# Heads in pairs, a prompt projection in three passes, and a last expert that norms its own rows

### What is the reference?

```python
def encoder_trunk(x, ...):                       # called for the prompt and for the sample
    h = rms_norm(x, norm_mix_g)
    q, k, v, u = split(h @ w_in, [512, 1024, 1536])      # u: 1536 columns
    attn = dilated_attention_mixture(q * 64 ** -0.5, k, v)   # 8 heads of 64, ALiBi, 3 windows
    hy = hyena_operator(u, ...)                              # short conv, two long convolutions
    mixed = concat([rms_norm(attn, attn_out_g), rms_norm(hy, hyena_out_g)])
    x = x + mixed @ w_out
    x = x + expert_choice_ffn(rms_norm(x, norm_ffn_g), ...)
    return rms_norm(x, final_g)

def expert_choice_ffn(x, w_router, w_gate, w_up, w_down):   # 16 experts, 2816 hidden columns
    gates, idx = top_k(softmax(x @ w_router).T, 2 * N // 16)  # 32 prompt rows, 64 sample rows each
    # for each expert:
    hdn = silu(x[ids] @ w_gate) * (x[ids] @ w_up)
    out[ids] += (hdn @ w_down) * gate
```

### Which lines change?

Attention: all four loops (TensorE, VectorE, and what they wait for) go by pairs of heads: both scores of a pair, the products with V of the pair two before, then the transposes of the pair before. Projection: the prompt's activations are split into a high and a low part like the sample's, and the prompt tile is computed in the same three passes from the split weights; `w_low` of the first two weight tiles moves ahead. End: the six tiles of `y_rows` are loaded, their squares summed and their rows normed and stored while the last expert still runs, without the last expert's part; its 96 rows are gathered a second time from `y_rows`, the gated result is added on chip, squared, normed and scattered straight into the outputs, after the six early stores have landed. Cut to its core:

```diff
 def project_prompt(r):
-    pe.wait_ge(w_raw_in[r % W_RAW], 16 * (r // W_RAW + 1))
+    pe.wait_ge(w_lo, r + 1)
     for k in range(KD):
-        mm = pe.matmul(bank[2 * (r % 2) + 1][:, 0:L_PROMPT], w_raw[r % W_RAW][:, k, :], hT_prompt[:, k, :],
-                       start=(k == 0), stop=(k == KD - 1))
+        for n, (w_part, h_part) in enumerate(((0, 0), (0, 1), (1, 0))):
+            mm = pe.matmul(bank[2 * (r % 2) + 1][:, 0:L_PROMPT], w_parts[r % 2][w_part][:, k, :],
+                           hT_prompt[h_part][:, k, :],
+                           start=(k == 0 and n == 0), stop=(k == KD - 1 and n == 2))
...
-            for s in range(2, UNITS + 3):
-                if s < UNITS:
-                    scores(s)
-                if 2 <= s < UNITS + 2:
-                    turn_probs(s - 2)
-                if s >= 3:
-                    times_v(s - 3)
+            for pair in range(1, PAIRS + 2):
+                if pair < PAIRS:
+                    scores(2 * pair)
+                    scores(2 * pair + 1)
+                if pair >= 2:
+                    times_v(2 * pair - 4)
+                    times_v(2 * pair - 3)
+                if pair <= PAIRS:
+                    turn_probs(2 * pair - 2)
+                    turn_probs(2 * pair - 1)
...
 @block.sync
             for n in range(start + (EXPERTS - 2) * UNITS_PER_EXPERT, ALL_UNITS):
                 sp.wait_ge(lo_done, raw_before(n) + 1)
                 load_unit(n, *unit_at(n))
+                i = n - FIRST_Y_LOAD                       # ALL_UNITS - 12
+                if 0 <= i < TILES:
+                    if i == 0:
+                        sp.wait_ge(scattered, 16 * (EXPERTS - 1))
+                    sp.dma_start(yfin[:, i, :], y_dram[i * P:(i + 1) * P, :]).then_inc(yfin_in[i], 16)
...
+            for n in range(POOL_ROWS):                     # 3
+                sp.wait_ge(fin_row_dve, n + 1)
+                store_rows(POOL_ROWS + n)
+                sp.wait_ge(fin_row_pool, n + 1)
+                store_rows(n)
...
 @block.tensor
+            def multiply_last(n, c, count):                # the last unit: one half of the columns after the other
+                w_hi, w_lo = (by_rows(sp_unit[n % SPLIT_RING][half], "d", c) for half in range(2))
+                pe.wait_ge(lo_done, count + 1)
+                for half in range(2):
+                    for j in range(2):
+                        mm = three_passes(bank[4 + half][0:SLOTS, :], hsT[0][:, j, :], hsT[1][:, j, :], ...)
+                    mm.then_inc(half_mm, 1)
...
 @block.scalar   (in the last expert, behind hi_part(n + SPLIT_RING, e))
+                            i_row = e * UNITS_PER_EXPERT + n + SPLIT_RING - FIRST_Y_SQUARE if last else -1
+                            if 0 <= i_row < TILES:
+                                act.wait_ge(yfin_in[i_row], 16)
+                                square_sum(yfin[:, i_row, :], N_FIN + i_row, fin_junk)
...
                             gate_silu(after)
+                            if last and after == CHUNKS - 1:
+                                take_root(16, N_FIN, TILES)
...
-            act.wait_ge(scattered, 16 * EXPERTS)
-            act.wait_ge(gathered, 16 * (EXPERTS + 1))
-            for i in range(TILES):
-                act.wait_ge(yfin_in[i], 16)
-                square_sum(yfin[:, i, :], N_FIN + i, xreg[:, 0:W].bitcast(BF16))
-                take_root(16 + i, N_FIN + i, 1)
+            act.wait_ge(fin_rinv, 1)
+            for i in range(POOL_ROWS):
+                act.activation(yfin[:, i, :], yfin[:, i, :], ACT.Copy,
+                               scale=rinv[:, N_FIN + i:N_FIN + i + 1]).then_inc(fin_scaled, 1)
+            for half in range(2):
+                act.wait_ge(ysc_done, 2 * EXPERTS + 1 + half)
+                act.wait_ge(ssq_done, N_LAST + half)
+                act.activation(fin_junk[0:SLOTS, half * W:(half + 1) * W], ysc[:, half * W:(half + 1) * W], ACT.Square,
+                               accum_out=ssq[0:SLOTS, N_LAST + half:N_LAST + half + 1]).then_inc(ssq_done, 1)
+            act.wait_ge(msq_done, 18)
+            act.activation(root[0:SLOTS, N_LAST:N_LAST + 1], msq[0:SLOTS, N_LAST + 1:N_LAST + 2],
+                           ACT.Sqrt).then_inc(root_done, 1)
...
 @block.vector
+            for pair in range(1, PAIRS + 2):               # in place of the loop by single heads
+                if pair < PAIRS:
+                    bias_scores(2 * pair)
+                    bias_scores(2 * pair + 1)
+                if pair <= PAIRS:
+                    copy_probs(2 * pair - 2)
+                    copy_probs(2 * pair - 1)
+                if pair >= 2 and (2 * pair - 3) % HEADS == HEADS - 1:
+                    attention_row((2 * pair - 3) // HEADS)
...
-            for i in range(TILES):
-                mean_square(N_FIN + i, 1, D, N_FIN + i + 1)
-                inverse_root(16 + i, N_FIN + i, 1)
-                normed(yfin[:, i, :], yfin[:, i, :], N_FIN + i, gbc[:, :], fin_row)
+            for i in range(POOL_ROWS + 1, TILES):          # row tile 3 is normed inside the last expert
+                final_row(i)
+            dve.wait_ge(gate_set, EXPERTS)
+            dve.wait_ge(y_rows_in, 16)
+            for half in range(2):
+                dve.wait_ge(half_mm, half + 1)
+                dve.scalar_tensor_tensor(ysc[:, half * W:(half + 1) * W], bank[4 + half][0:SLOTS, :], gate_now,
+                                         xg[:, half * W:(half + 1) * W], ALU.mult, ALU.add).then_inc(ysc_done, 1)
...
+            dve.wait_ge(root_done, 17)
+            step(dve.reciprocal(rinv[0:SLOTS, a:b], root[0:SLOTS, a:b]))
+            dve.scalar_tensor_tensor(ysc, ysc, rinv[0:SLOTS, a:b], gbc[0:SLOTS, :],
+                                     ALU.mult, ALU.mult).then_inc(last_rows, 1)
...
 @block.gpsimd   (after the loop over the first 15 experts)
+            pool.tensor_copy(gate_now, gateT[:, EXPERTS - 1:EXPERTS]).then_inc(gate_set, 1)
+            pool.wait_ge(gathered, 16 * EXPERTS)
+            pool.wait_ge(xe_mm, 2 * EXPERTS + 2)
+            pool.indirect_dma_start(xg, None, y_dram, bass.IndirectOffsetOnAxis(ap=idx_gather, axis=0),
+                                    bounds_check=last_row).then_inc(y_rows_in, 16)
+            for i in range(POOL_ROWS):
+                pool.wait_ge(fin_scaled, i + 1)
+                pool.tensor_tensor(yfin[:, i, :], yfin[:, i, :], gbc[:, :], ALU.mult).then_inc(fin_row_pool, 1)
+            pool.wait_ge(early_out, 16 * TILES)
+            pool.wait_ge(last_rows, 1)
+            pool.indirect_dma_start(out_sample[0], bass.IndirectOffsetOnAxis(ap=idx_last[0:CAP_SAMPLE, 0:1], axis=0),
+                                    ysc[0:CAP_SAMPLE, :], None, bounds_check=last_sample).then_inc(out_done, 16)
+            pool.indirect_dma_start(out_prompt[0], bass.IndirectOffsetOnAxis(ap=idx_last[0:CAP_PROMPT, 1:2], axis=0),
+                                    ysc[CAP_SAMPLE:SLOTS, :], None, bounds_check=last_prompt).then_inc(out_done, 16)
+            pool.wait_ge(out_done, 32)
```

More of the change, by code:

```diff
@@ L134, in encoder @@
         h_split = [region("h_high", 24, 16, F32R), region("h_low", 0, 16, F32R)]
+        hp_split = [region("h_prompt_high", 40, 8, F32R), region("h_prompt_low", 16, 8, F32R)]
         w_in_split = region("w_in_split", 88, 16, F32R)
@@ L148, in encoder @@
         gbc = sb("gbc", [P, D])
[L149 to L152, removed]
+        ssq = sb("ssq", [P, 32])
+        msq = sb("msq", [P, 32])
+        root = sb("root", [P, 32])
+        rinv = sb("rinv", [P, 32])
         negmax = sb("negmax", [P, TILES * HEADS])
@@ L171, in encoder @@
         x_early = view(breg, 36, (TILES, D))
-        hT_prompt = view(hreg, 16, (KD, L_PROMPT))
+        hT_prompt = [reg[:, :].rearrange("p (k t) -> p k t", k=KD) for reg in hp_split]
         hT_sample = [reg[:, :].rearrange("p (k t) -> p k t", k=KD) for reg in h_split]
@@ L254, in encoder @@
         idxf = view(breg, 94, (SLOTS,), EXPERTS)
-        idxT = view(xreg, 21.5, (EXPERTS + 1,), SLOTS).bitcast(U32)
+        idxT = view(xreg, 21.5, (EXPERTS,), SLOTS).bitcast(U32)
+        idx_last = view(xreg, 23, (2,), CAP_SAMPLE).bitcast(U32)
         gateT = view(xreg, 22, (EXPERTS,), SLOTS)
@@ L260, in encoder @@
         yfin = view(hreg, 0, (TILES, D))
+        fin_junk = view(breg, 88, (W,)).bitcast(BF16)
         bank = [ctx.enter_context(nc.psum_tensor(f"bank{i}", [P, 512], F32)) for i in range(8)]
@@ L302, in encoder @@
         yfin_in = [sem(f"yfin_in{i}") for i in range(TILES)]
-        fin_row, out_done = sem("fin_row"), sem("out_done")
-        N_X, N_MIX, N_HY, N_FFN, N_FIN = 0, 6, 12, 18, 24
+        fin_rinv, fin_row_dve, fin_row_pool = (sem(n) for n in ("fin_rinv", "fin_row_dve", "fin_row_pool"))
+        half_mm, y_rows_in, last_rows = (sem(n) for n in ("last_half_mm", "y_rows_in", "last_rows"))
+        fin_scaled = sem("fin_scaled")
+        early_out, out_done = sem("early_out"), sem("out_done")
```

(101 more changed lines are left out.)

### What does the profiler show before the change?

The page is one execution under the profiler, slowest core; times in us unless marked ns, Lnnn a source line. Parts: engine busy times, 40 slices in busy tenths (PEclk is TensorE's granted clock), DMA queues, the critical chain, the costliest instruction groups (busy, mean ns, idle before and its releaser), DMA issues.

```text
span 2220.6 us, 26707 instructions
## 1 busy us (share of the span) xinstructions
PE 2105.2 (95%) x9684; PEld 1504.6 (68%) x9684; DVE 1686.7 (76%) x1386; ACT 1280.9 (58%) x1092; POOL 176.3 (8%) x117
## 2 busy tenths in 40 slices
PE   6999999896967999999999999999999999999994
PEld 5876786332855777777777777777777777777773
DVE  3345434869355888888888888888888888888885
ACT  3233221112224777777777777777777777777774
POOL 0000000314020010110101001010010101101010
PEclk9999998898978999999999999999999999999997
DMA  6110412001368899999999999999999999999993
GB/s 195 58 38 1 133 52 77 0 28 40 141 232 281 310 367 382 374 371 384 366 382 371 369 386 367 385 369 377 380 369 386 366 379 374 373 384 368 382 360 121
DMA packets 300901, 614.99 MB, mean 277 GB/s; under 512 B 18232, under 2 KB 79032, under 8 KB 300730
## 3 DMA queue, kind: packets, MB, share of 16 engines
q1 hardware_dynamic: 297162, 601.44, 74.8%
q0 software_dynamic: 3696, 12.98, 2.5%
HBM read 598.65 MB, written 15.73 MB: 277 GB/s over the span
## 4 chain that ended last, share of the span: by engine, by line
PE 91%; DVE 6%; DMA 1%; issue 1%; ACT 1%; SPq 0%; POOL 0%; DVEq 0%; POOLq 0%; ACTq 0%
PE bank L821 22%; PE bank L819 22%; PE bank L820 22%; PE bank L555 6%; PE bank L565 4%; PE bank L750 3%; PE bank L591 2%; DVE hreg L1334 2%; PE bank L708 2%; PE bank L610 2%; PE bank L847 1%; PE bank L600 1%; DVE areg L1184 1%; DVE wreg L1334 1%; PE bank L691 1%
## 5 line engine op out<-in xcount | busy, mean ns | idle before, releaser
L1492 DVE TENSOR_TENSOR split_ring<-breg,split_ring 128x2048 fp32r<-128x2048 f32 x522 | 1195.2, 2290 | 195.5 <-ACT split_ring L1080 195.5
L1080 ACT CAST split_ring<-breg 128x2048 fp32r<-128x2048 f32 x525 | 1004.3, 1913 | 405.2 <-PE bank L821 402.1
L819 PE MATMUL bank<-split_ring,xe_split 128*96 128x512 f32 (+1 forms) x1536 | 582.6, 379 | 1.6 <-DVE xe_split L1503 1.6
L821 PE MATMUL bank<-split_ring,xe_split 128*96 128x512 f32 (+1 forms) x1536 | 578.6, 377 | 0.0
L820 PE MATMUL bank<-split_ring,xe_split 128*96 128x512 f32 (+1 forms) x1536 | 574.5, 374 | 0.0
L821 PEld LDWEIGHTS bank<-split_ring,xe_split 128*96 128x96 f32 x1536 | 247.9, 161 | 90.6
L820 PEld LDWEIGHTS bank<-split_ring,xe_split 128*96 128x96 f32 x1536 | 249.1, 162 | 86.1
L819 PEld LDWEIGHTS bank<-split_ring,xe_split 128*96 128x96 f32 x1536 | 248.5, 162 | 85.7 <-DVE xe_split L1503 1.9
L819 PE MATMUL bank<-split_ring,ht_split 128*96 128x512 f32 x704 | 277.5, 394 | 0.8 <-DVE ht_split L1510 0.8
L821 PE MATMUL bank<-split_ring,ht_split 128*96 128x512 f32 x704 | 276.7, 393 | 0.0
L820 PE MATMUL bank<-split_ring,ht_split 128*96 128x512 f32 x704 | 276.0, 392 | 0.0
(11 more groups left out here) (192 smaller groups left out, 1723.0 us busy)
## 6 DMA issues: line engine op xcount, KB each, us to landing
breg<-in_w_up SPq DMA_DIRECT2D x176, 1024.0 KB, 7.3
breg<-in_w_gate SPq DMA_DIRECT2D x175, 1024.0 KB, 6.6
breg<-in_w_down SPq DMA_DIRECT2D x174, 1024.0 KB, 7.1
wreg<-in_w_in SPq DMA_DIRECT2D x24, 512.0 KB, 3.8
breg<-in_attn_bias SPq DMA_DIRECT2D x1, 3584.0 KB, 12.5
wreg<-in_w_out SPq DMA_DIRECT2D x3, 1024.0 KB, 7.2
y_rows<-xreg SPq DMA_DIRECT2D x6, 512.0 KB, 2.6
hreg<-y_rows SPq DMA_DIRECT2D x6, 512.0 KB, 6.5
```

Of the source, the lines that this page charges most:

```text
L819: pe.matmul(out, x_hi, w_hi, start=start, stop=False)
L821: return pe.matmul(out, x_lo, w_hi, start=False, stop=stop)
L1080: act.copy(sp_unit[n % SPLIT_RING][0], raw[slot]).then_inc(hi_done, 1)
L1492: dve.tensor_tensor(sp_unit[s][1], raw[later_place(n, e)[0]], sp_unit[s][0].bitcast(F32), ALU.subtract).then_inc(lo_done, 1)
```

### How fast was the old version?

| what | value |
|---|---|
| time, median of three runs | 2216.79 us (2216.62 to 2216.93) |
| the profiled execution: its own time, its span | 2222.85 us, 2220.6 us |
| busy: TensorE, VectorE, ScalarE, GpSimd | 2105.2, 1686.7, 1280.9, 176.3 us |
| chain that ended last, share by engine | TensorE 91%, VectorE 6% |
| granted TensorE clock, whole span (1.00 is 2.4 GHz) | 0.971 |
| 165 to 270 us (end of the attention, second projection): TensorE, VectorE, ScalarE busy | 103.99, 56.56, 32.18 of 105 us |
| 325 to 400 us: GpSimd, four operations on 128x512 | 5.98 us |
| 2100 to 2180 us (last expert): TensorE, VectorE, ScalarE busy, DMA share | 80.00, 69.71, 58.89 of 80 us, 0.82 |
| 2180 to 2221 us (end): TensorE, VectorE, ScalarE busy | 12.84, 17.94, 14.44 of 41 us |

### Did it help?

The kernel now needs 1.6% less time.

The changed kernel takes 2180.95 us (median of four runs, 2177.56 to 2186.76) against 2216.70 us before; the ratio is 0.9842, 95% interval 0.9818 to 0.9867. The profiled execution took 2183.69 us with a span of 2181.9 us, 38.7 us under the span before.

A forecast was written before the change was run, and what follows sets the result against it. TensorE was taken to bound the kernel at all three places; attention 17, projection 13 and end 10.5 us, less 2 us for starved TensorE, summed to 38.5 us saved, so 2178 us, range 2166 to 2191.

The forecast's parts named there:

- attention in pairs: Attention: pairing all heads hides half of the scores' 43 us, about 21 us; some comes back, so 17 us saved.
- prompt projection in three passes: Projection: 24 multiplications at 0.12 us, about 2.85 us, replace a 3.45 us prompt tile; 22 tiles save 13 us.
- first two tiles and start: Projection's start: the first two prompt tiles now wait for their split weights; nothing counted for them.
- tail behind the last product: Kernel end: scatters wait for three GpSimd rows at some 3 us each; 16.5 us remain of 27, 10.5 us saved.
- lost inside the experts: Last expert: squares that ScalarE takes on between the weight casts may starve TensorE for 2 us.
- The strongest way to slower: Attention: each pair's steps stay in series, about 8.5 us instead of 4.8; some 70 us lost, time near 2262 us.

### Why was the prediction right?

The forecast was 2178 us with a range of 2166 to 2191, a gain of 38.5 us; measured were 2180.95 us, 35.8 us under the median before, and in the two traces 38.7 us. The main cause of the gain is the attention in pairs of heads: two scores that lie on different halves of the 128 partitions run at the same time on TensorE. A pair's scores take 1.06 us; with both heads of a pair on the same 64 partitions and all else equal they take 1.91 us, and the whole kernel 2202.25 us. The mechanisms were right for attention, projection and tail. That the sums agree to 0.2 us is luck: the attention gave 3.7 us more than forecast, the experts lost 2.4 us more, and smaller misses make up the rest.

| term | forecast us | measured in the traces us |
|---|---|---|
| attention in pairs | 17 | 20.7 |
| prompt projection in three passes | 13 | 12.4 |
| first two tiles and start (within the spread of the runs) | 0 | 0.8 |
| tail behind the last product | 10.5 | 9.8 |
| lost inside the experts | -2 | -4.4 |
| output projection and routing | 0 | -0.6 |
| sum | 38.5 | 38.7 |

- **Attention, undersized.** The step was: half of the 43 us of scores is 21 us, of which some comes back because the exponentials and copies of a pair have to fit behind fewer TensorE pieces; 17 us. Almost nothing came back. The stage from the first scores to the last product with V took 104.5 us with single heads in the otherwise changed kernel and 83.8 us with pairs, 20.7 us less. (Before the change it took 105.1 us; the other 0.6 us are a prompt tile that lies in this stage.) Of the 20.7 us, 16.6 us are the overlap (the stage took 100.4 us in pairs with both heads on one half), and 4.1 us come from the grouping, which the forecast did not name. It held both in one price, since it halved the time of lone scores: a lone one takes 1.05 us, a second one behind it on the same partitions only 0.86 us more. The Trainium skill, page "TensorEngine Tiling (Array Packing)", section "Key Properties", says that different tiles of TensorE, each tied to its partitions, can run matmuls in parallel and that a change of the tiling mode drains TensorE; the 1.06 against 1.91 us agree with the first, and the 0.19 us that a score costs beyond 0.86 us when it stands alone fit the second, which no run here isolates.
- **The strongest way to slower did not happen.** It was that each pair's steps would stand in series at about 8.5 us instead of 4.8 us, and the time end near 2262 us; before the change two heads took 4.96 us, and with 70 us lost and 21.5 us gained elsewhere its own terms give 2265 us. A pair took 3.87 us, with TensorE without a gap in the sample heads: VectorE needs less than that for a pair (two biases of 0.69 and two copies of 0.69 us, and two short reads of 0.08 us, 2.9 us in all), and ScalarE too (two exponentials of 0.71 us and two short reads of 0.19 us, 1.8 us).
- **Projection, right.** The step was that 24 products of 256 columns at 0.12 us replace a prompt tile of 3.45 us. They take 2.87 us. At the same points of the work the kernel gained 5.1 us ahead of the attention's stage, 0.6 us for the one tile inside it and 6.7 us behind it, 12.4 us, against 22 times 0.58, 12.8 us.
- **Tail, right, and for the reason named.** The forecast was that the scatters wait for three rows multiplied on GpSimd at some 3 us each, so that 16.5 us of 27 us remain. The multiplications take 8.22 us, the last store behind them 3.49 us, then come the two scatters; from the end of the last product (2164.65 us) to the end of the span are 17.2 us, against 27.0 us before. The multiplications start at 2162.53 us, ahead of the last product's end, so the last expert's own result is not what the end waits for.
- **Last expert, right in kind, wrong in mechanism and size.** The step was that six square sums on ScalarE between the casts may starve TensorE for 2 us. The loss was 4.4 us, and the work is not its cause: with the same six squares five weight units later the experts take 1510.2 us, against 1514.9 us as changed and 1510.5 us before. In the changed kernel ScalarE, which works in order, waits 4.3 us for rows that are still landing beside a full stream of weights (396 GB/s; 13.4 us from issue to landing, 6.5 us in the tail before), and the casts stand behind those waits.
- **The end as a whole is a small part.** Tail and loss together are 5.4 us of the 38.7 us.

### What carries over to other kernels?

Two products over 64 partitions took 1.06 us together on different halves and 1.91 us on the same half: put them side by side, one on the lower and one on the upper 64 partitions, in different banks as here, and group the pieces on either side of them, since the grouping by itself gave another 4.1 us. What one sees at a single place in the old trace (here two scores that happened to be adjacent, at the price of one) could here be carried to all of them almost without a discount, the other engines' work per pair (2.9 and 1.8 us) being shorter than TensorE's 3.87 us. And when work is moved into a busy loop, place it by when its data land, not by when there is room: an in-order engine that waits for a load also holds up what stands behind it, here the casts, at 4.4 us.

### What did the runs show of the hardware?

**The clock of the convolution stage differs between executions, whatever the version.** From the last transpose of u to the last inverse transform the stage took 175.3 us before and 175.3 us after, 174.9 us with pairs on one half and 175.2 us with later squares, but 168.7 us with single heads and 169.1 us with only attention and projection changed, though none of these edits touches it. The windows of the changed kernel, and behind them those of the kernel with only attention and projection changed (us; busy time of TensorE's products, its weight loads, VectorE, ScalarE and GpSimd; granted clock, DMA share, GB/s):

```profile
331.00:341.00 10.00, 9.19 (x20) 3.78 (x19) 3.78 (x7) 0.48 (x1) 0.00 (x0) 0.77 0.73 285
341.00:351.00 10.00, 10.00 (x13) 3.67 (x13) 4.14 (x7) 0.00 (x0) 0.00 (x0) 0.55 0.00 0
```

```profile
331.00:341.00 10.00, 9.19 (x25) 3.99 (x24) 4.63 (x8) 0.48 (x1) 0.00 (x0) 1.00 0.83 325
341.00:351.00 10.00, 9.63 (x22) 3.87 (x22) 5.79 (x11) 2.26 (x5) 0.00 (x0) 1.00 0.00 1
```

The granted clock of TensorE (the third figure from the end) goes down from 2.4 GHz to 1.2 GHz in one execution and stays up in the other, on the same work: in both, TensorE had just stood idle for 0.81 us, around a VectorE step of 0.57 us (at 332.66 and at 333.64 us). Products of 0.86 us take 1.71 us until the clock is back, and the stage is 6 us longer. That is about the distance between the two groups of single runs, but only one execution of each kernel has a trace, and the stage is not the only cause: the traced execution with the squares later has the longer form and is yet the fastest of its four runs (2178.91 to 2182.42 us). What parts the others, some 3 us (as 2183.69 and 2186.76 us of the changed kernel), is not explained.

**VectorE and GpSimd hold each other up.** While GpSimd multiplies its rows, VectorE's operations with two inputs from SBUF grow. The timeline of VectorE in the tail after the change:

```profile
2161.63 4.61 DVE L1226 SCALAR_TENSOR_TENSOR hreg<-hreg,rinv,gbc 128x1024 f32<-128x1024 f32 x2
...
2167.68 0.15 DVE L1618 TENSOR_SCALAR msq<-ssq 96x1 f32<-96x1 f32 x1
2168.57 2.18 DVE L1621 SCALAR_TENSOR_TENSOR msq<-ssq,msq 96x1 f32<-96x1 f32 x1 [0.74 <-ACT breg L1181]
```

The same stretch by line: VectorE's three row norms and GpSimd's three multiplications (duration in ns, least, median and most; first and last start in us):

```profile
L1226 DVE SCALAR_TENSOR_TENSOR hreg<-hreg,rinv,gbc x3: 1276/1285/3416, 2157.2 to 2162.8; 128x1024 f32<-128x1024 f32 x3
L1701 POOL TENSOR_TENSOR hreg<-hreg,gbc x3: 2331/2631/3325, 2162.5 to 2168.4; 128x1024 f32<-128x1024 f32 x3
```

An operation on one column with two inputs from SBUF lasts 2.18 us and ends at 2170.75 us, with GpSimd's last multiplication; one with a single such input, which also ran beside GpSimd, took 0.15 us. The third of these row norms, in the midst of GpSimd's multiplications, takes 3.42 us instead of 1.28 us. The Trainium skill, page "SBUF — State Buffer", section "Who interferes with whom", says that a VectorE instruction with two SBUF inputs contends with a GpSimd instruction that reads SBUF, and that the port pair they share is an exclusive lock; this trace agrees. The 2.18 us cost nothing here, since the early stores ended later (2174.25 us) than the last rows were ready (2172.50 us). But GpSimd's first two multiplications, which overlap that row norm, take 2.63 and 3.33 us, and the third 2.33 us; all three stand on the chain that ends the kernel, so up to 1.3 us of the tail may come from it, which no run here isolates.
